# Reordering the Gram products, the mean and the inversion's first steps among the projection's matmuls

## The edit

The lists of steps of the tiles `v` and `q` are rewritten. In `PLAN`, `mu` of the pair before moves from part 5 of tile `v`, where it stood behind `g4`, to part 4, ahead of it. `g4` and `p2`, `g0` and `g1` move one part later each. `g2`, `g3`, `v0` and `v1` move behind `@v` into parts 0 and 1 of tile `q`, `g2` ahead of `va`, and `lp` and `ls` move from part 1 of `q` to part 2. `z1` and all behind it stay where they were. `PLAN0` is changed in the same way, for pair 0; it takes `q` from `PLAN`.

```diff
 PLAN = {
     "k": "-@g -u1 -th | -s1 -mr | zw -u2 | -r2 za -mg | pc | -a2 pe | | -s2",
     "r": "@k | -r3 | sq | -a3 ss | p1 | -s3 ps | | b1 b2a",
-    "v": "@r | | b2b | -my | g4 p2 | -mu g0 | g1 | g2 g3 v0",
-    "q": "v1 @v -va | lp ls | | | z1 | zs1 pd | | d1 ds1",
+    "v": "@r | | b2b | -my | -mu | g4 p2 | g0 | g1",
+    "q": "@v v0 g2 -va | g3 v1 | lp ls | | z1 | zs1 pd | | d1 ds1",
     "kr": "@q | rqa z2 | zs2 | rqb d2 ds2 | | z3 | tv | d3",
...
 PLAN0 = {
     **PLAN,
     "k": "| | | | | | |",
     "r": "@k | | | sq | zw | za pc | ss pe | p1 ps",
-    "v": "@r b1 | b2a | b2b | | g4 p2 | g0 | g1 | g2 g3 v0",
+    "v": "@r b1 | b2a | b2b | | | g4 p2 | g0 | g1",
 }
```

## What the kernel has to compute

```python
def _wkv_step(S, inp):
    r, w, k, v, kk, b = inp
    sa = jnp.einsum('bhvk,bhk->bhv', S, -kk)
    S = S * w[:, :, None, :] + sa[..., :, None] * b[:, :, None, :] + v[..., :, None] * k[:, :, None, :]
    y = jnp.einsum('bhvk,bhk->bhv', S, r)
    return S, y
...
    mu = jnp.mean(y, axis=-1, keepdims=True)
    var = jnp.mean(jnp.square(y - mu), axis=-1, keepdims=True)
    y = (y - mu) * lax.rsqrt(var + LNX_EPS) * hp(lnx_g) + hp(lnx_b)
```

## Where the time went without the edit

| | |
|---|---|
| time, median of 3 runs | 1965.68 us (1965.46 to 1967.95) |
| profiled execution, its own time | 1965.68 us, span 1963.7 us |
| TensorE busy | 1621.0 us, 83% of the span |
| VectorE busy | 600.9 us, 31% |
| ScalarE busy | 288.2 us, 15% |
| GpSimd busy | 119.4 us, 6% |
| chain that ended last | PE 57%, DMA 33%, DVE 6% |

### Profiler output for the unedited kernel

One profiled execution on the slowest core, in us unless ns is written; L12 is line 12 of the kernel. 1 busy time (PEld: TensorE's weight loads), 2 busy tenths in 40 slices (PEclk: granted clock), 3 DMA queues, 4 the chain that ended last, 5 costly groups with the idle time before them and its releaser, 6 DMA issues.

```text
span 1963.7 us, 25583 instructions
## 1 busy us (share of the span) xinstructions
PE 1621.0 (83%) x9086; PEld 1002.5 (51%) x9086; DVE 600.9 (31%) x1095; ACT 288.2 (15%) x577; POOL 119.4 (6%) x101
## 2 busy tenths in 40 slices
PE   8899999999999999999997576675766857576665
PEld 4677778787878787867774222131222312222111
DVE  6536454646364545531021111010111101111013
ACT  2222222222222222210030000000000000000002
POOL 1101111110102020200000000000000000000000
PEclk9999999999999999999998878787878878788778
DMA  7223231313232233138249999999999999999997
GB/s 290 82 80 116 80 115 68 106 69 120 71 109 85 88 106 104 64 115 316 101 172 421 427 427 428 429 429 428 428 429 429 429 428 429 428 429 428 428 409 260
DMA packets 71615, 510.34 MB, mean 260 GB/s; under 512 B 20464, under 2 KB 23664, under 8 KB 37648
## 3 DMA queue, kind: packets, MB, share of 16 engines
q1 hardware_dynamic: 71520, 509.60, 64.0%
q0 software_dynamic: 48, 0.12, 0.0%
HBM read 499.87 MB, written 9.82 MB: 260 GB/s over the span
## 4 chain that ended last, share of the span: by engine, by line
PE 57%; DMA 33%; DVE 6%; issue 1%; SPq 1%; ACT 0%; DVEq 0%; ACTq 0%
DMA arena<-w_up 22%; PE ps_PJ L659 21%; DMA arena<-w_down 11%; PE ps_C L992 8%; PE ps_PJ L858 7%; DVE arena L1344 6%; PE ps_C L719 2%; PE ps_C L742 2%; SPq L515 1%; PE ps_C L1043 1%; PE ps_SB L1043 1%; PE ps_YB L1043 1%; PE ps_C L725 1%; PE ps_RT L824 1%; PE ps_SB L778 1%
## 5 line engine op out<-in xcount | busy, mean ns | idle before, releaser
L659 PE MATMUL ps_PJ<-arena 128*128 128x320 f32 x1792 | 535.3, 434 | 0.0
L992 PE MATMUL ps_C<-arena 128*32 128x512 f32 x2048 | 286.9, 723 | 187.9 <-DMA arena<-w_gate 110.8
L659 PEld LDWEIGHTS ps_PJ<-arena 128*128 128x128 f32 x1792 | 324.2, 191 | 112.4 <-issue 11.5
L992 PEld LDWEIGHTS ps_C<-arena 128*32 128x32 f32 x2048 | 79.4, 130 | 388.6 <-issue 386.2
L1344 DVE TENSOR_TENSOR arena<-arena,ps_PJ 128x512 f32<-128x512 f32 (+2 forms) x112 | 73.5, 657 | 611.2 <-PE ps_PJ L958 489.6
L1075 ACT ACTIVATE arena<-ps_C 128x512 f32<-128x512 f32 (+1 forms) x76 | 45.4, 597 | 1058.6 <-PE ps_C L992 579.9
L1344 DVE TENSOR_TENSOR arena<-arena 128x320 f32<-128x320 f32 (+13 forms) x254 | 143.9, 566 | 49.1 <-ACTq L379 25.9
L1832 POOL TENSOR_TENSOR arena<-arena 128x640 f32<-128x640 f32 (+2 forms) x80 | 113.6, 1420 | 714.9 <-ACTq L379 643.1
L858 PE MATMUL ps_PJ<-arena 128*128 128x320 f32 x512 | 144.2, 437 | 2.1 <-DVEq L379 2.1
L858 PEld LDWEIGHTS ps_PJ<-arena 128*128 128x128 f32 x512 | 96.4, 192 | 42.4 <-issue 6.0
L1043 PE MATMUL ps_C<-arena 128*32 128x512 f32 x224 | 41.4, 820 | 79.1 <-DMA arena<-w_down 78.0
(11 more groups left out here) (184 smaller groups left out, 1380.6 us busy)
## 6 DMA issues: line engine op xcount, KB each, us to landing
arena<-w_up SPq DMA_DIRECT2D x64, 2048.0 KB, 20.2
arena<-w_down SPq DMA_DIRECT2D x64, 2048.0 KB, 20.7
arena<-w_gate SPq DMA_DIRECT2D x60, 2048.0 KB, 20.5
arena<-win SPq DMA_DIRECT2D x59, 1024.0 KB, 4.8
arena<-w_out SPq DMA_DIRECT2D x16, 1024.0 KB, 5.9
arena<-w_gate SPq DMA_DIRECT2D x8, 1024.0 KB, 10.2
arena<-xT SPq DMA_DIRECT2D x8, 640.0 KB, 6.8
arena<-s_ret SPq DMA_DIRECT2D x8, 512.0 KB, 4.0
```

Of the source, the lines that this page charges most:

```text
L659: last = mm(pj(j)[:, 0:T], wt[j % NSLOT][:, kt, :], hT[:, kt, :], start=kt == 0, stop=kt == KT - 1)
L992: last = mm((GB, UB)[u][h * CAP:(h + 1) * CAP, :], xg[:, kt, h * CAP:(h + 1) * CAP], w[h][:, k, :], start=kt == 0, stop=kt == KT - 1)
```

## Forecast, written ahead of the run

TensorE was taken as the bound where the change acts; seven pairs losing 1.83 us each (12.8 us), with -0.2 us in pair 0, gave +12.6 us and a forecast of 1978.3 us, range 1973 to 1984.

## On the chip

New time over old: 1.0102, so slower.

The changed kernel took 1986.76 us (median of 4 runs, 1985.43 to 1987.39) against 1966.49 us of the kernel before in the same comparison: a ratio of 1.0102, 95% interval 1.0084 to 1.0119. It is slower by some 20 us, 8 us more than forecast and outside the range. The profiled execution took 1987.42 us, span 1985.3 us.

The account below looks back on a forecast made before the run.

Parts of the forecast that it names:

- That `g4`'s own wait would go: TensorE, first Gram product: moved one part (1.08 us) later, it loses its wait on VectorE, 0.70 us in a later pair.
- That `mu`, in `g4`'s old place, would wait longer than `g4` had: TensorE behind `b2b`: `mu` needs VectorE's copy of `y`, ending at 271.66, so starts near 271.9, 0.88 us later than `g4` did.
- That `lp` and `ls` would come one part later and no more: TensorE in tile `q`: `lp` and `ls` come at 280.81 + 0.88 + 1.08 = 282.77 us.
- That GpSimd's mask would then hold up `z1`: Chain from `lp` to `z1`: 0.13 us slack, chain 1.96 us later, so `z1` starts near 286.4, about 1.83 us later.
- That pair 0 would gain 0.2 us: Pair 0, without `mu`: shorter wait worth up to 1.08 us, nearly all taken back by the chain to `z1`; -0.2 us.
- The sum: Whole kernel: seven pairs lose 1.83 us each, 12.8 us, with -0.2 us in pair 0: +12.6 us.
- That it would be faster if neither `mu` nor `z1` waited: TensorE: then 0.70 us in seven pairs and 1.08 us in pair 0 go, 1959.7 us; chance of faster 0.04.

## Looking back

### Why the prediction was too small

The main cause: the new order sends TensorE into three waits that it did not have (a pair is one round of the main loop). `mu` (the sum of `y`) waits 1.65 us in each of seven pairs for VectorE's copy of `y`; `lp` (the transposes of the masked Gram products) waits 0.55 us for VectorE's mask of `g3`; and `z1` (the first level times the first inverse) waits 0.67 us for GpSimd's first mask. They cost more than the 0.70 us wait of the Gram product `g4` that the order removes: a full pair takes 104.40 us instead of 101.74 us, and seven times 2.66 us is 18.6 of the 20.3 us lost. With all three waits taken away and `g4` left in its new place, a full pair took 100.97 us and the kernel 1960.73 us, against 1986.76 us for the change and 1966.8 us before it.

- **That `g4`'s own wait would go: right.** In the seven later pairs it went from 0.70 us to nothing, in pair 0 from 7.6 to 6.5 us.
- **That `mu`, in `g4`'s old place, would wait longer than `g4` had: right.** The forecast was 0.88 us more a pair (its own rows give 0.85), the trace has 0.96 us. The signal that `y` is copied took 0.31 us, where the 0.21 us of `b2b`'s signal had been taken over: in the kernel's code VectorE sends `b2b`'s right behind the operation, and the one for `y` only after a second wait, for the count by which it has marked the copy's source free (L1547). That this makes the 0.10 us was not tried apart. With `mu` alone put back behind `g4` the kernel took 1973.19 us and a full pair 102.67 us: the wait of `mu`, with the slower start behind it, is worth 1.73 us in each of seven pairs.
- **That `lp` and `ls` would come one part later and no more: wrong. This is the step that failed.** The prediction added 0.88 us and one part of 1.08 us and had `lp` start at once. It left out what the change does on VectorE: tile `v`'s shift, five operations, now stands ahead of the masks of `g2` and `g3`, and `lp` needs those masks. `lp` waits 0.55 us for them and starts 0.70 us later than the parts alone would have it. The wait is small, but it is on TensorE, in every pair, and everything behind it moves with it: 0.70 us in seven pairs is 4.9 of the 7.7 us that the forecast was short. With the shift alone put behind the masks that wait is gone, a full pair takes 0.77 us less, and the kernel took 1979.31 us.
- **That GpSimd's mask would then hold up `z1`: right.** The forecast slack was 0.13 us, the measured distance from `lp` to `z1` shrank by 0.18 us, and `z1` waits 0.67 us in each pair. With `z1` alone put one part later the kernel took 1979.36 us, `z1` waits nowhere, and a full pair takes 0.94 us less.
- **That pair 0 would gain 0.2 us: wrong, and small.** `g4` waits 1.1 us less there, but `lp`'s wait for the mask (0.39 us) and `z1`'s for GpSimd (0.66 us) more than take it back; the next products, `d1`, come 0.7 us later than before. Some 0.3 us of that is the granted clock, which in this run came back later from its lower level.
- **The sum.** Forecast were 1.83 us in seven pairs, less 0.2 us: 12.6 us. The pairs ended 19.3 us later: 0.08 us a pair more from `mu`, 0.70 us from `lp`, about 0.06 us from `z1` (0.11 us by its slow start, less 0.05 us by which it comes closer behind `lp`), and 0.9 us in pair 0. The 20.3 us by which the medians differ holds 1 us more, which the pairs do not explain.
- **That it would be faster if neither `mu` nor `z1` waited: wrong as it stands.** Without these two waits alone a full pair would take 104.40 - 1.73 - 0.94 = 101.73 us, an estimate from the two single edits, and that is the kernel before again; `lp`'s wait had to go too. Then the kernel took 1960.73 us, near the 1959.7 us that the prediction named.

One thing is left open. The profiled run of the changed kernel loses another 2.3 us behind the pairs, in the first products of the output projection. In both kernels TensorE waits there for VectorE, first 2.12 us and then again a few us later, and its granted clock falls from the upper towards the lower of its two levels (2.4 and 1.2 GHz) for a while. The stretches as the view by windows gives them (us, then busy us and instructions of PE, PEld, DVE, ACT and POOL, the mean granted clock as a share of the upper level, DMA share and GB/s), in the kernel before between the two waits:

```profile
876.00:881.00 5.00, 4.32 (x10) 2.53 (x11) 1.74 (x5) 0.00 (x0) 0.00 (x0) 0.66 0.83 278
```

and in the changed kernel behind the second wait:

```profile
900.00:911.00 11.00, 10.31 (x34) 7.24 (x35) 0.98 (x2) 0.00 (x0) 0.00 (x0) 0.84 0.64 166
```

In the first the slow products only shorten the second wait, in the other they delay all that follows. With all three waits taken away the same 2.3 us appear, with one of the three taken away 0.2 to 0.5 us. What decides it was not tried. It is about a tenth of the difference of the profiled runs; the medians differ by 20.3 us, near the 19.3 us of the pairs.

### What to carry to other kernels

When a step is moved on the engine that sets the pace, look up in the trace, for each step that moves and each that then stands in its place, when its last operand is ready, on all the engines that walk the same list. The loss here came from steps that the change moved without TensorE doing any more work: one swap put a step that is ready late in front of one that is ready early, and another put five operations ahead of the two that TensorE needs. A wait of half a microsecond on the pacing engine counts in full in every round (`lp`'s 0.55 us cost 0.77 us a pair), and slack between two steps has to be worked out anew whenever one of them moves and the other doesn't. Price such a change by the time of one repeating round, which here repeats within 0.02 us, and not by the first round, whose clock differed from run to run.

### What the hardware showed that was not expected

VectorE was busy 19 us less for the same 1095 instructions, and the kernel became slower. The shift of `v` ends with two operations that each read two operands from SBUF. In the kernel before they ran beside GpSimd's level masks, as the timeline of pair 2 shows:

```profile
282.83 3.21 DVE L1344 SCALAR_TENSOR_TENSOR arena<-arena 128x256 f32<-128x256 f32 x2
...
284.42 3.15 POOL L1832 TENSOR_TENSOR arena<-arena 128x640 f32<-128x640 f32 x2 [0.18 <-POOL arena L1832]
```

In the changed kernel the same two run ahead of GpSimd's masks:

```profile
283.50 0.81 DVE L1344 SCALAR_TENSOR_TENSOR arena<-arena 128x256 f32<-128x256 f32 x2
...
288.88 1.53 POOL L1832 TENSOR_TENSOR arena<-arena 128x640 f32<-128x640 f32 x1 [61.80 <-ACTq L379]
```

3.21 us against 0.81 us, while GpSimd's first mask took 1.54 us in one and 1.53 us in the other: beside GpSimd, VectorE's operations took four times as long and GpSimd's no longer. Eight pairs at 2.40 us are the 19 us by which VectorE's busy time fell, from 600.9 to 581.6 us. The Trainium skill, "SBUF — State Buffer", section "SBUF: two separate sides", says of the ports that the two engines share that one of the two gets them for a whole instruction and the other blocks; it counts VectorE's operations with two inputs in SBUF among those that need them, against a GpSimd operation that reads SBUF. The trace agrees: GpSimd's mask started first, at 282.70 us, and each of VectorE's two operations took about as long as one of GpSimd's (1.69 and 1.48 us against 1.54). The slow place was the better one here: with the shift put back beside GpSimd's masks VectorE's busy time rose to 608.5 us (a copy of 128 x 8 ahead of the two was caught as well, 1.19 us against 0.17), and the kernel took 1979.31 us where the change took 1986.76 us, because nothing on TensorE waited for those two operations.
